# Second tile's attention scores moved between the first tile's probability transposes and values, with two gate blocks and a softmax scaling moved

## What was changed

On TensorE, gate block 1 goes from behind tile A's transposes to ahead of them; the scores of tile B go from behind the values of tile A to between its transposes and its values; gate block 3 goes from behind the sample group's output transposes (`soT`) to ahead of them. ScalarE drains gate block 1 ahead of tile A's copies. On VectorE, the scaling of tile B (`weigh(B)`) goes ahead of the scalings of the sample group's output (`spv`) and the copies of `soT`. The order of the PSUM jobs follows. No instruction is added or removed, and no size changes.

```diff
@@ psum_jobs
-    jobs += [(f"pTA.{i}", "a") for i in range(4)] + [("ga1", "a"), ("pvA", "a")]
-    jobs += [(f"scB.{j}", "v") for j in range(AG)]
-    jobs += [("spT0", "v"), ("spT1", "v"), ("ga2", "a"), ("spv0", "v"), ("spv1", "v"), ("soT0", "v"), ("soT1", "v"),
-             ("ga3", "a")]
+    jobs += [("ga1", "a")] + [(f"pTA.{i}", "a") for i in range(4)]
+    jobs += [(f"scB.{j}", "v") for j in range(AG)] + [("pvA", "a")]
+    jobs += [("spT0", "v"), ("spT1", "v"), ("ga2", "a"), ("spv0", "v"), ("spv1", "v"), ("ga3", "a"),
+             ("soT0", "v"), ("soT1", "v")]
@@ TensorE, attend(t)
+                if t == A:
+                    first_gate(1)
                 pe.wait_ge(scaled, t + 1)
                 for i in range(4):
...
                     close(ins)
-                first_gate(1 if t == A else 4)
+                if t == A:
+                    scores(B)
+                else:
+                    first_gate(4)
                 bank = open_(f"pv{'AB'[t]}")
@@ TensorE, main order
             attend(A)
-            scores(B)
             pe.wait_ge(sprobs_ready, 1)
...
+            first_gate(3)
             for grp in range(2):
                 bank = open_(f"soT{grp}")
                 need(pe, f"spv{grp}")
                 close(pe.transpose(bank[:, 0:P], so[:, grp, :], ident))
-            first_gate(3)
             attend(B)
@@ ScalarE, turn(t)
+                if t == A:
+                    keep_gate(1)
                 for i in range(4):
...
-                keep_gate(1 if t == A else 4)
+                if t == B:
+                    keep_gate(4)
@@ VectorE
                 release(dve.tensor_copy(pnT[:, grp, :], bank[0:SAMP, P:2 * P]), job)
+            weigh(B)
             for grp in range(2):
                 job = f"spv{grp}"
...
                 release(ins, job)
-            weigh(B)
```

## The program it belongs to

```python
def sink_softmax(s, mask, sink):
    s = jnp.where(mask, s, NEG_INF)
    m = jnp.maximum(jnp.max(s, axis=-1, keepdims=True), sink)
    e = jnp.exp(s - m)
    return e / (jnp.sum(e, axis=-1, keepdims=True) + jnp.exp(sink - m))
...
    s = jnp.einsum('bnqkgd,bnskd->bnkgqs', qb, kk) * (A_HEAD_DIM ** -0.5)
    p = sink_softmax(s, mask[None, :, None, None], sinks.reshape(A_KV_HEADS, A_GROUP, 1, 1))
    o = jnp.einsum('bnkgqs,bnskd->bnqkgd', p, vv)          # 2 blocks of 128 queries, 8 heads
...
    # the sample group does the same over a cache of 128 keys and its 4 new ones
    m = jax.nn.sigmoid(gate_a) * (ya @ w_branch_a) + jax.nn.sigmoid(gate_b) * (yb @ w_branch_b)
    x = x + m @ w_out
    x = x + peer(...)      # product-key experts: 8 heads x 16 rows of peer_u and peer_v per token
```

## Where the time went without the edit

| what | value |
|---|---|
| measured time, median of 3 | 964.89 us |
| profiled execution, time | 966.01 us |
| its span | 964.0 us |
| TensorE busy | 732.3 us (76%) |
| VectorE busy | 591.5 us (61%) |
| ScalarE busy | 383.5 us (40%) |
| granted TensorE clock, 85 to 270 us | 1.00 |
| exponentials of tile B on ScalarE | 127.56 to 131.70 us |
| chain that ended last | DMA 43%, TensorE 34%, VectorE 11%, ScalarE 6%, issue 5% |

### Its profile

The page is one execution under the profiler, slowest core; times in us unless marked ns, Lnnn a source line. Parts: engine busy times, 40 slices in busy tenths (PEclk is TensorE's granted clock), DMA queues, the critical chain, the costliest instruction groups (busy, mean ns, idle before and its releaser), DMA issues.

```text
span 964.0 us, 13022 instructions
## 1 busy us (share of the span) xinstructions
PE 732.3 (76%) x4618; PEld 379.3 (39%) x4618; DVE 591.5 (61%) x1472; ACT 383.5 (40%) x1175; POOL 297.2 (31%) x317
## 2 busy tenths in 40 slices
PE   6999989999999777766756666765766766766664
PEld 4777777576676323212312312311411411211121
DVE  2121463473656988766787667777766766754454
ACT  2141433332244544436574334335334334333344
POOL 3100010203232533433343343333333433333330
PEclk9999999999999877955775855756855855555555
DMA  9832228727999999999999999999999999999994
GB/s 332 292 128 88 88 88 256 274 66 279 421 425 422 426 426 426 426 426 427 426 426 428 425 427 427 426 427 423 427 426 426 426 426 427 427 425 428 425 426 173
DMA packets 67671, 347.39 MB, mean 360 GB/s; under 512 B 8932, under 2 KB 14151, under 8 KB 30727
## 3 DMA queue, kind: packets, MB, share of 16 engines
q0 software_dynamic: 42352, 306.16, 75.7%
q1 hardware_dynamic: 25120, 40.34, 12.3%
q10 hardware_dynamic: 134, 0.08, 0.0%
HBM read 344.03 MB, written 3.54 MB: 361 GB/s over the span
## 4 chain that ended last, share of the span: by engine, by line
DMA 43%; PE 34%; DVE 11%; ACT 6%; issue 5%; POOL 0%; ACTq 0%; DVEq 0%; POOLq 0%
DMA uv<-in_peer_uv,idx 42%; PE ps L708 10%; PE ps L1134 5%; DVE uv L2041 4%; PE ps L818 3%; PE ps L1147 3%; PE ps L1058 2%; PE ps L1112 2%; PE ps L700 1%; PE ps L799 1%; ACT wz L1456 1%; ACT acts L1453 1%; ACT L1445 1%; ACT acts L1445 1%; DMA gvec<-in_g_gla_norm 1%
## 5 line engine op out<-in xcount | busy, mean ns | idle before, releaser
L2041 DVE CUSTOM_DVE_ANT_0 uv<-ps,uv 128x1024 f32<-128x1024 f32 x288 | 350.7, 1222 | 188.5 <-DMA uv<-in_peer_uv,idx 160.8
L669 POOL DMA_INDIRECT uv<-in_peer_uv,idx x288 | 274.6, 953 | 460.0 <-PE ps L1134 397.1
L1134 PE MATMUL ps<-uv,wz 128*32 128x256 f32 x2304 | 265.6, 548 | 197.4 <-ACT wz L1456 196.8
L1445 ACT ACTIVATE acts<-dots 128x1 f32<-128x1 f32 x288 | 58.1, 202 | 364.7 <-DVE dots L2041 364.4
L1134 PEld LDWEIGHTS ps<-uv,wz 128*32 128x32 f32 x2304 | 54.0, 129 | 375.1 <-ACT wz L1456 352.1
L708 PE MATMUL ps<-hT,ring 128*128 128x256 f32 (+2 forms) x512 | 123.0, 399 | 0.0
L708 PEld LDWEIGHTS ps<-hT,ring 128*128 128x128 f32 x512 | 96.2, 190 | 22.4 <-issue 1.0
L1456 ACT ACTIVATE wz<-cst,acts 128x32 f32<-128x32 f32 x288 | 92.6, 322 | 9.4
L1453 ACT ACTIVATE acts<-acts,wT 128x1 f32<-128x1 f32 x288 | 84.8, 295 | 9.4
L1112 PE MATMUL ps<-hla,e 128*128 128x512 f32 x160 | 76.5, 568 | 9.6 <-DVE dots L2041 8.5
L1112 PE MATMUL ps<-hlb,e 128*128 128x512 f32 x128 | 72.3, 663 | 0.0
(11 more groups left out here) (338 smaller groups left out, 715.6 us busy)
## 6 DMA issues: line engine op xcount, KB each, us to landing
ring<-in_w_in SPq DMA_DIRECT2D x8, 2048.0 KB, 8.5
uv<-in_peer_uv,idx POOLq DMA_INDIRECT x288, 20.2
tslot<-in_w_out SPq DMA_DIRECT2D x2, 2048.0 KB, 20.0
ring<-in_w_peer_q SPq DMA_DIRECT2D x2, 2048.0 KB, 18.1
tslot<-in_w_branch_a SPq DMA_DIRECT2D x2, 1024.0 KB, 10.2
tslot<-in_w_branch_b SPq DMA_DIRECT2D x1, 2048.0 KB, 16.9
ring<-in_w_out SPq DMA_DIRECT2D x1, 2048.0 KB, 8.8
tslot<-in_w_peer_q SPq DMA_DIRECT2D x1, 2048.0 KB, 8.3
```

The lines of the kernel that those rows point to most:

```text
L669: pool.indirect_dma_start(uv[s][:, :], None, peer_uv, bass.IndirectOffsetOnAxis(ap=idx[:, u, at:at + 1], axis=0)).then_inc(uv_landed[s], 16)
L1134: ins = pe.matmul(ps[32 * c:32 * c + 32, bank, c0:c0 + 256], wz[q % NS], uv[s][:, D + 256 * c:D + 256 * c + 256], start=opens, stop=True, ...
L1445: act.activation(acts[:, 0, s:s + 1], dots[:, s:s + 1], ACT.Gelu).then_inc(gelu_done, 1)
L2041: dve.tensor_tensor_reduce(u, rows, u, 1.0, 0.0, ALU.mult, ALU.add, dots[:, s:s + 1]).then_inc(dotted, 1)
```

## Timing with the edit

Change in run time: -0.58%.

The kernel went from 965.36 us (median of 6 runs, 964.72 to 966.18) to 960.12 us (6 runs, 959.81 to 960.81): 5.2 us less, ratio 0.9942 with a 95% interval of 0.9933 to 0.9952.

The account below looks back on a forecast made before the run. TensorE was taken to bound the kernel where the change acts; starting tile B's transposes 4.2 us earlier gave 964.9 - 4.2 = 960.7. The prediction was 960.8 us, range 959.4 to 963.0.

Parts of the forecast that it names:

- Gate block 1 covers the first scaling, and the sample group's copies are done in time: TensorE, attention stage: gate block 1 (3.6 us) removes the 1.75 us wait; copies done by 125.7 remove the 0.76 us wait.
- The scaling of tile B takes 3.8 us and ends about when gate block 3 does, so the sample output's transposes wait 0.3 us each: VectorE: scaling (0.4 plus 3.8 us) ends near 132.6, gate block 3 at 132.7; two soT transposes wait some 0.3 us each.
- The softmax of tile B as the last wait: TensorE waits 1.88 us before tile B's probability transposes; reordered, these start near 133.7 instead of 137.93, gaining 4.2 us.
- Everything behind moves along: After the stage: work triggered by TensorE, weight loads too, moves along; the long gather stage ends earlier by the same 4.2 us.
- The way to end slower, a fall of the clock brought forward: Merge work: denser TensorE stretch brings the clock's fall forward, delaying gathers; could end at 967 us; chance of slower 0.06.

## Looking back

### Why the prediction was right, and where it was short

The prediction was 960.8 us, 4.2 us less than before. The measured median is 960.12 us, 5.2 us less. That the level came within 0.7 us while the gain was short by 1.0 us is in part luck: the prediction started from 964.89 us, and the median of all six runs before is 965.36 us.

**Main cause.** TensorE bounds this part of the kernel, and the new order covers its four waits there with work that it has anyway. The stage from the quarter gate (the 64 matmuls ahead of the first tile's transposes) to the second tile's first probability transpose took 30.42 us before and takes 25.08 us after. Of these 5.34 us, 4.67 are the four waits by name (1.75 for the first tile's scaling, 0.76 for the sample group's copies, 0.28 for a sample output, 1.88 for the second tile's scaling). The other 0.67 lie at the seams between groups, which overlap when TensorE does not wait. The median fell by 5.2 us, so the whole of it arrives at the end.

**"Gate block 1 covers the first scaling, and the sample group's copies are done in time": right.** Both waits (1.75 and 0.76 us) are gone. The kernel with the first half of the change alone (gate block 1 and the scores of tile B moved; gate block 3 and the scaling of tile B left behind the sample group's steps) had a stage of 27.62 us and took 962.66 us (beside 965.88). It needs the moved scores: with gate block 1 moved alone, a wait of 1.07 us for ScalarE's copies of the transposed probabilities appeared in the place that it had left, the stage took 29.78 us, and the time did not move (965.85 us, ratio 0.9998 with an interval of 0.9987 to 1.0009).

**"The scaling of tile B takes 3.8 us and ends about when gate block 3 does, so the sample output's transposes wait 0.3 us each": the step that failed.** The scaling took 2.29 us and no transpose waited. The step carried over a length that had been measured while GpSimd was multiplying. The trace before had a row that says so: the scaling of tile A, with GpSimd idle, on VectorE's timeline,

```profile
111.24 1.62 DVE L1689 TENSOR_TENSOR sm<-sm,soft 128x1408 f32<-128x1408 f32 x1
```

is 1.15 ns a column, and 2048 columns at that rate are 2.36 us. For the small sum and the reciprocal ahead of the scaling the prediction did take the short length of tile A, 0.4 us, and not the 1.0 us of tile B (133.06 to 134.06).

What stretched the scaling is GpSimd. Before, GpSimd's two products began at 131.88 us and the scaling at 134.06; in the new order the scaling begins at 127.51 and the products at 127.97. With the products of the kernel before moved behind tile B's transposes and nothing else changed, the scaling took 2.29 us, the stage 28.53 us, and the kernel 964.03 us (beside 965.88). The Trainium skill, in "SBUF — State Buffer" under "Who interferes with whom", says that a VectorE instruction with two SBUF inputs and a GpSimd instruction that reads SBUF exclude each other, and that the one that starts first holds the way for its whole length. The traces agree: 3.81 us against 2.29 where the product was first, and 5.55 us against 3.85 for the two products where the scaling was first. They also agree with the whole length: a scaling of 2.29 us that starts only when the products before end (135.73 us) would end at 138.02, and it ended at 137.87; 3.85 us of products that start only when the scaling after ends (129.80) would end at 133.65, and they ended at 133.52.

**Size of the miss.** The prediction put tile B's transposes 4.2 us earlier, and they came 5.3 us earlier within the stage. From the end of gate block 3 to these transposes it allowed 1.0 us, and 0.21 us was needed (131.28 to 131.49): 0.8 us of the miss. Of the 1.5 us by which the scaling is shorter no more than this can show, as gate block 3 runs until then in any case. The other 0.3 us had gathered by the end of gate block 3, from lengths that were taken a little long, gate block 2 the most (3.6 us, where it needed 3.46).

**The softmax of tile B as the last wait: right in kind, wrong about its cause.** The wait of 1.88 us was treated as a matter of place in the order alone. With the first half of the change alone the stage took 27.62 us and this wait was still 1.74 us; with GpSimd's products put behind tile B's transposes on top of that, and gate block 3 and the scaling still not moved, it took 25.57 us, and the kernel 961.34 us (beside 965.88). So of the 2.54 us that the second half of the change (gate block 3 and the scaling) is worth, 2.05 are also to be had by taking GpSimd out of the way. In the change itself both things happen at once: the scaling starts earlier, and it starts ahead of GpSimd.

**The two moves of the second half need each other: not said in the prediction, shown by the runs.** With only the scaling put back behind the sample output's copies, TensorE waited 3.69 us, the stage took 28.94 us and the kernel 965.62 us. With only gate block 3 put back, it waited 2.42 us, the stage took 30.37 us and the kernel 965.30 us. Both stand beside 965.78 us before, so with one of the two moves missing nearly the whole gain of the first half is lost as well. The wait is one part of this. The other is the granted clock, which in both profiles fell to about 0.55 of full around or behind the wait: that cost 1.6 to 1.7 us behind the stage in the first, and 2.5 us within it in the second.

**"Everything behind moves along": right.** From tile B's transposes to the first gather it is 82.75 us before and 82.78 after, and from there to the end 743.32 and 743.53. The weight loads, which are released by TensorE's progress, moved with it and no wait for one appeared.

**The way to end slower, a fall of the clock brought forward: one fall came, and it cost 0.1 us.** The granted clock is 1.00 through the whole stage, and 0.62 in the long last stretch of both kernels. The profile after shows 0.57 from 193 to 197 us, where the one before stays at 1.00 (199 to 204 us there). The 80 matmuls that run there took longer (19.22 us in place of 17.54), but they ran into time in which TensorE had waited before (1.36 us for the expert lists, now none): the lists' transposes come 80.66 us after tile B's transposes, and 80.54 us before the change.

### What to carry to other kernels

A block that is moved to fill a wait may have been filling one already: look up what ran beside it before counting the gain, and bring something for the place that it leaves. Take the length of an instruction that will run in other company from a row where it ran alone. VectorE operations on two SBUF operands should be checked against what GpSimd does at that moment, and moving GpSimd's work by one wait value can be worth as much as a reordering. On an engine that sets the pace, count a wait with the overlap that it breaks: 0.67 us for four waits here.

### What the runs showed that was not expected

Around a wait of TensorE the granted clock can fall, and then the wait costs more than its length. In the run with gate block 3 put back, the clock was 0.55 from 129 to 136 us, around a wait of 2.42 us, and a block of 16 matmuls took 6.21 us in place of 3.72. In the run with the scaling put back it was 0.57 from 137 to 141 us, after a wait of 3.69 us. In the run with gate block 1 moved alone the busy times by stretch (bounds, length, busy us of PE, PEld, DVE, ACT, POOL, granted clock, DMA share, GB/s) read

```profile
212.00:217.00 5.00, 3.63 (x19) 2.93 (x17) 4.17 (x13) 0.73 (x2) 0.00 (x0) 1.00 0.00 0
217.00:222.00 5.00, 5.00 (x20) 4.24 (x21) 0.29 (x2) 0.00 (x0) 2.02 (x2) 0.66 0.25 69
```

with TensorE 3.63 of 5 us busy ahead of the fall, a wait of 1.37 us in them, and wholly busy in it. There it took 10.23 us from the expert lists to the experts' first rows, in place of 8.56. The length of a wait alone does not decide it: the kernel before had the same wait at that place, 1.36 us, and waits of 1.75 and 1.88 us in the attention stage, and its clock was 1.00 at both. In two profiles, of the kernel after and of the run with the first half and late GpSimd products, the clock fell near 194 us behind waits of only 0.66 and 0.52 us. Each fall was seen in one profile of its kernel, so whether it comes in every execution, and what decides it, stays open. The stage of the run with the scaling put back is 1.48 us shorter than before, which promises 964.3 us; its ten times lie between 965.12 and 966.30 us, which suggests that the fall is common there. The Trainium skill, in "TensorE: Matmul & The Clock Gate" under "What's actually happening", lists two states of the clock, 1.2 and 2.4 GHz, and says that the traces of three kernels held no step between them. The stretches fit that: the clock reads 0.50 from 138 to 140 us in the run with the scaling put back, and from 130 to 136 us in the one with gate block 3 put back, and 1.00 a few us on either side, so that means such as 0.55 and 0.57 are stretches mostly at the lower level, with an edge at the higher one.
